# Masking the half product of a triangular inverse on VectorE, and copying the grown inverses on ScalarE, in the recurrence of a two-block model

## The chip, the cores and the metric

The kernel runs on one core of a Trainium2 chip. The metric is the device time of one execution in microseconds (us); the kernel before has a median of 2863.74 us over three runs (2863.36 to 2864.04). The core has five engines with a queue each, which run side by side and wait for one another by semaphores: TensorE (PE; its weight loads are shown apart as PEld), VectorE (DVE), ScalarE (ACT), GpSimd (POOL) and SyncE (SP, which here only starts transfers). Matmul results go to PSUM, in banks of 512 columns of four bytes; all else lies in SBUF.

## The reference, cut to what matters

The program computes two transformer blocks one after the other. The change touches one part of the second block, a linear recurrence over 768 tokens with eight heads of 64 channels and two directions (a delta rule with decay, as in RWKV). In the reference it is a scan over tokens; what it computes for one head and direction is

```
for t in tokens:                       # S: 64 x 64 state of one head and direction
    S = S * decay[t] + (S @ a[t]) * b[t]^T + v[t] * k[t]^T
    y[t] = S @ r[t]
```

The kernel does it in chunks of 64 tokens. Inside a chunk the term `S @ a[t]` couples every token with all earlier ones through a strictly lower triangular 64 x 64 matrix N (the masked product of a and b), so that the inverse of I - N is needed: 16 such inverses per chunk (8 heads, 2 directions), one after the other for 12 chunks. The rest of the two blocks (projections, three kinds of attention, experts, norms) is left out here.

## The kernel before, in words

The recurrence is the stage `Wkv` (line 2029). Its 12 steps (`STEPS`, one chunk each) follow each other strictly, since the state goes from one to the next. Each engine has its own function in the stage (`tensor`, `scalar`, `vector`, `gpsimd`), and its instructions run in the order in which that function writes them; the engines meet through counted semaphores (`self.at(name, n, i)` is the i-th event of that name in step n). On TensorE the first 11 steps are one loop whose waits compare with registers, which are raised after each wait by an instruction of their own (`wait`, line 2192, `reg_add`); the last step is written out with constants.

The inverse is built by doubling. `x` holds the 16 inverses of the diagonal blocks found so far, `xt` the same turned (transposed); they begin as identity with the first products in blocks of two, and in five levels (`LEVELS`) the blocks grow from 2 to 64. The 16 matrices of 64 x 64 lie in one tile of 128 x 512, and each operation on them is 32 matmuls of 64 x 64 on TensorE, or one instruction of 128 x 512 on another engine. A level is

```
half        psum 6,7 = lo^T x          lo: the part of N that joins two blocks at this level (32 matmuls, L2211)
copy        t1 = psum 6,7              ScalarE, L2373, "level_half_copied"
grow        psum 4,5 = xt^T t1         32 matmuls, L2224 (not in the last level)
add         x = x + psum 4,5           VectorE, L2468, "level_added"
grow_turned psum 3 = t1^T xt           32 matmuls, L2232
add         xt = xt + psum 3           VectorE, L2471, "level_added"
```

`lo` for each level is the product of `lt` (N, masked once per step by VectorE) and a constant mask `joins`; GpSimd makes it, one level or two ahead, in two buffers (L2556, "level_blocks"). The next `half` waits for the grown `x` and for `lo`.

Between `half` and `grow` TensorE is given other work of the step: `gram(2)` in level 0 (L2161), `w_from_state` in level 1, half of `w_from_keys` in levels 2 and 3, and `y_from_state` in level 4 (L2258). After level 4 come the first products of the next step (`first_grams`, two times L2161), `u` (L2307), `turned_gram`, `y_from_keys` (L2266), the state (L2317, L2321) and the output (L2325); then the next step begins with transposes (L2184) and `key_grams` (L2169).

VectorE in a step: two masks on the key products (L2460), one on the last gram (L2420), the additions of the levels, and between them pieces of the next step: `removal` (L2407, after level 1 and after level 2; the first waits for the exponentials "exps"), `replacement` (L2416, after level 3), `reading` (L2412, after `y_from_state`), `low` (L2420 and L2427, the mask on N and the first `x` of the next step), `new_keys` (L2402), `up` (L2433), then the state and the outputs. ScalarE in a step: three copies of transposes (L2369), a copy per level (L2373), and behind the copies of levels 0 to 3 `decays` (L2347), `growths` (L2353, which gives "exps"), `scaled` (four times L2360) and the copy of w (L2382, "w_copied", for which `y_from_state` waits); last the copy of u (L2384). GpSimd: `lo`, `key_totals` (L2541), `keyed` (L2511, L2514), the identity presets of `x` and `xt` (L2518), and `more_factors` (L2535), for which the transposes of the next step wait.

Of the kernel before, what the change touches and what calls it, by code (L numbers as in the profile page):

```python
# [2028 lines left out]
class Wkv(Stage):  # L2029
# [7 lines left out]
    def __init__(self, k, w, y, ksum):  # L2037
# [4 lines left out]
        for name, per in (("exps", 1), ("keyed", 1), ("read", 1), ("keys_scaled", 1), ("new_keys", 1), ("factors", 1), ("more_factors", 1),  # L2042
                          ("key_totals", 1), ("grams", 3), ("tokens", 3), ("token_rows", 3), ("more_grams", 1), ("last_grams", 1),
                          ("presets", 2), ("masked", 3), ("more_masked", 2), ("level_blocks", self.LEVELS),
                          ("level_half", self.LEVELS), ("level_half_copied", self.LEVELS), ("level_summed", sums),
                          ("level_added", sums), ("w_summed", 4), ("w_copied", 1), ("u_summed", 1), ("u_copied", 1),
# [4 lines left out]
             "level_blocks": tuple(range(5)), "level_half_copied": tuple(range(5)), "level_added": tuple(range(9)),  # L2051
# [82 lines left out]

    def by_rows(self, first):

        return self.kern.psum[:, first:first + 2, 0:256].rearrange("p r (a m) -> p a r m", a=2)
# [5 lines left out]
    def tensor(self, pe):  # L2143
# [59 lines left out]
        def step(n, more):  # L2203
            def half(lv):
                if lv:
                    wait("level_added", n, self.sum_of(lv - 1, 0))
                else:
                    wait("token_rows", n, 1)
                wait("level_blocks", n, lv)
                for c, e, d in units:  # L2210
                    last = t.matmul(bank_of(6, d, c, e, self.home(c, d)), self.plain(w.lo[lv % 2], c, e, d), self.plain(w.x, c, e, d),  # L2211
                                    start=True, stop=True)
                last.then_inc(self.sem("level_half"), 1)

            def ready(lv):
                wait("level_half_copied", n, lv)
                if lv:
                    wait("level_added", n, self.sum_of(lv - 1, 1))
# [3 lines left out]
            def grow(lv):  # L2222
                for c, e, d in units:
                    last = t.matmul(bank_of(4, self.home(c, d), c, e, d), self.turned(w.xt, c, e, d), self.turned(w.t1, c, e, d),  # L2224
# [3 lines left out]
            def grow_turned(lv):  # L2228
                if lv == 0:
                    wait("more_masked", n, 0)  # L2230
                for c, e, d in units:
                    last = t.matmul(self.turned(psum[:, 3, :], c, e, d), self.turned(w.t1, c, e, d), self.turned(w.xt, c, e, d),  # L2232
# [72 lines left out]
            wait("level_added", n, self.sum_of(last_lv, 1))  # L2305
# [34 lines left out]
    def scalar(self, act):  # L2340
# [25 lines left out]
        def step(n):  # L2366
# [25 lines left out]
    def vector(self, dve):  # L2392
# [29 lines left out]
        def low(n):  # L2422
            dve.wait_ge(*self.at("grams", n, 0))
            dve.wait_ge(*self.at("grams", n, 1))
            mask(0, w.lt, w.strict).then_inc(self.sem("masked"), 1)
            dve.wait_ge(*self.at("presets", n, 0))
            v.copy_predicated(out=self.four(w.x), mask=spread(w.first_low.bitcast(I32)),  # L2427
                              data=self.by_head(*self.GRAMS[1])).then_inc(self.sem("masked"), 1)

        def up(n):  # L2430
# [3 lines left out]
                              data=self.by_head(*self.TURNED_GRAM)).then_inc(self.sem("masked"), 1)  # L2434

# [20 lines left out]
        def step(n):  # L2456
# [46 lines left out]
    def gpsimd(self, pool):  # L2503
# [11 lines left out]

        def preset(x):
            eye = w.eye.rearrange("p (a t) -> p a t", a=1).broadcast_to([P, 8, CHUNK])
# [26 lines left out]

        preset_plain(0)
# [3 lines left out]
        for n in range(self.STEPS):  # L2549
            for lv in range(self.LEVELS):  # L2550
                m = w.joins[:, lv * CHUNK:(lv + 1) * CHUNK].rearrange("p (a t) -> p a t", a=1).broadcast_to([P, 8, CHUNK])
# [1624 lines left out]
```

## Time and profile before

| | |
|---|---|
| median of three runs | 2863.74 us |
| the profiled execution | 2863.22 us, of which its trace spans 2861.4 us |
| the stage `Wkv` in it | from about 1347 to 1643 us |
| TensorE busy (matmuls) | 2508.4 us, 88% of the span |
| VectorE busy | 1637.7 us, 57% |
| ScalarE busy | 1215.2 us, 42% |
| GpSimd busy | 426.4 us, 15% |

The shares of the whole span say little about this change, because the stage is a tenth of the span and has its own limits. What is to be read is one step of the recurrence in the timeline: when each engine starts an instruction, how long it takes, and which instruction ended the idle time ahead of it. All steps from the third to the eleventh repeat with the same distances, so one of them (1475 to 1501 us) stands for them.

### The profile page before, as it was taken

How to read it: one execution, taken by the hardware profiler on the slowest of the kernel's cores; microseconds unless marked ns; L12 is line 12 of the kernel's file. 1: busy time of each engine (PE TensorE's matmuls, PEld its weight loads, DVE VectorE, ACT ScalarE, POOL GpSimd, SP SyncE). 2: the span in 40 equal slices, each digit the busy share in tenths (PEclk: the TensorE clock that was granted, in tenths of full speed). 3: DMA queues.
4: the chain of work that ended last, by engine and by line, in shares of the span. 5: the costliest groups of instructions: out<-in, count | busy, mean ns of one | idle time of the engine just before them, and what ended most of it. 6: DMA issues, size and time to landing. Idle time of an engine off the chain costs nothing.

```text
span 2861.4 us, 55427 instructions
## 1 busy us (share of the span) xinstructions
PE 2508.4 (88%) x23264; PEld 1945.2 (68%) x23264; DVE 1637.7 (57%) x2360; ACT 1215.2 (42%) x1740; POOL 426.4 (15%) x412
## 2 busy tenths in 40 slices
PE   6979889999978779997888887899977889988996
PEld 5745577787857436785888765777766656767774
DVE  3655535555442274445566564588965355548895
ACT  2433333222231216424333324278864247446784
POOL 1010001000010020002455401122220030012221
PEclk9978989999999779998999988999988899999997
DMA  4246922222211000100000031199863100017995
GB/s 176 89 154 254 351 87 96 96 88 97 93 61 45 25 0 1 78 16 5 2 0 0 10 139 61 68 385 378 339 263 133 66 1 2 25 70 286 355 345 199
DMA packets 63892, 353.33 MB, mean 123 GB/s; under 512 B 15329, under 2 KB 15345, under 8 KB 27248
## 3 DMA queue, kind: packets, MB, share of 16 engines
q1 hardware_dynamic: 41792, 292.60, 26.9%
q0 software_dynamic: 21936, 58.50, 5.5%
q8 instruction: 109, 1.79, 0.2%
q14 instruction: 55, 0.45, 0.0%
HBM read 344.91 MB, written 36.70 MB: 133 GB/s over the span
## 4 chain that ended last, share of the span: by engine, by line
PE 72%; DVE 8%; ACT 5%; issue 4%; PEld 3%; DVEq 3%; DMA 2%; POOL 1%; POOLq 1%; ACTq 1%; PEldq 1%
PE psum L642 13%; PE psum L436 12%; PE psum L3271 9%; PE psum L3293 4%; PE psum L1187 4%; PE psum L1827 3%; PE psum L1206 3%; PE psum L1197 3%; PE psum L2882 2%; PEld psum L436 2%; PE psum L2232 2%; PE psum L1733 2%; PE psum L2211 1%; PE psum L3236 1%; PE psum L1045 1%
## 5 line engine op out<-in xcount | busy, mean ns | idle before, releaser
L436 PE MATMUL psum<-arena_r 128*128 128x512 f32 (+1 forms) x976 | 312.3, 361 | 4.3 <-DVE weight_slots_r L462 4.2
L642 PE MATMUL psum<-arena_r 128*128 128x512 f32 x704 | 250.8, 397 | 10.8 <-issue 4.0
L436 PE MATMUL psum<-arena_r,weight_slots_r 128*128 128x512 f32 (+1 forms) x696 | 249.1, 358 | 0.0
L457 ACT ACTIVATE arena_r<-weight_slots 128x1024 fp32r<-128x1024 f32 x73 | 76.4, 1057 | 334.5 <-PE psum L436 251.1
L642 PE MATMUL psum<-arena_r,weight_slots_r 128*128 128x512 f32 x528 | 209.1, 396 | 0.0
L436 PEld LDWEIGHTS psum<-arena_r 128*128 128x128 f32 x976 | 179.3, 190 | 36.0 <-issue 4.3
L436 PE MATMUL psum<-h_t_r,arena_r 128*128 128x512 f32 (+1 forms) x528 | 192.7, 365 | 0.0
L3225 DVE TENSOR_TENSOR weight_slots_r<-weight_slots,arena_r 128x2048 fp32r<-128x2048 f32 x78 | 177.6, 2290 | 20.1 <-ACT arena_r L3220 19.7
L3225 DVE TENSOR_TENSOR weight_slots_r<-weight_slots,h_t_r 128x2048 fp32r<-128x2048 f32 x72 | 163.9, 2290 | 20.9 <-ACT h_t_r L3220 20.8
L642 PEld LDWEIGHTS psum<-arena_r 128*128 128x128 f32 x704 | 133.8, 190 | 45.6 <-issue 13.6
L1271 DVE TENSOR_REDUCE stat<-psum 128x1 f32<-128x768 f32 (+1 forms) x112 | 98.7, 881 | 108.1 <-PE psum L1187 107.9
L3271 PE MATMUL psum<-weight_slots_r,arena_r 128*128 128x512 f32 x400 | 157.7, 394 | 0.0
L3220 ACT ACTIVATE arena_r<-weight_slots 128x2048 fp32r<-128x2048 f32 x78 | 148.2, 1919 | 17.4 <-DMA weight_slots<-in_weights 16.7
L436 PEld LDWEIGHTS psum<-arena_r,weight_slots_r 128*128 128x128 f32 x696 | 131.7, 189 | 20.3
L3220 ACT ACTIVATE h_t_r<-weight_slots 128x2048 fp32r<-128x2048 f32 x72 | 136.8, 1920 | 17.4 <-DMA weight_slots<-in_weights 16.9
L3271 PE MATMUL psum<-arena_r 128*128 128x512 f32 x416 | 132.2, 399 | 10.1 <-issue 7.5
L642 PE MATMUL psum<-h_t_r,arena_r 128*128 128x512 f32 x352 | 140.3, 399 | 0.0
L1187 PE MATMUL psum<-arena 64*128 64x384 f32 (+2 forms) x416 | 121.0, 532 | 8.6 <-POOL arena L1237 4.9
L3271 PE MATMUL psum<-h_t_r,arena_r 128*128 128x512 f32 x384 | 122.5, 400 | 5.7 <-issue 5.7
L642 PEld LDWEIGHTS psum<-arena_r,weight_slots_r 128*128 128x128 f32 x528 | 100.2, 190 | 22.6
L462 DVE TENSOR_TENSOR weight_slots_r<-weight_slots,arena_r 128x1024 fp32r<-128x1024 f32 x73 | 88.4, 1219 | 45.2 <-ACT arena_r L457 44.3
L3379 POOL DMA_INDIRECT arena<-h_rows,arena x50 | 71.7, 1435 | 274.1 <-PE psum L3236 190.0
(469 smaller groups left out, 5485.0 us busy)
## 6 DMA issues: line engine op xcount, KB each, us to landing
weight_slots<-in_weights SPq DMA_DIRECT2D x277, 1024.0 KB, 6.8
arena<-y_rows POOLq DMA_DIRECT2D x20, 512.0 KB, 7.9
h_rows<-arena POOLq DMA_DIRECT2D x10, 512.0 KB, 2.9
x_keep<-x_t POOLq DMA_DIRECT2D x1, 3072.0 KB, 9.0
x_t<-x_keep POOLq DMA_DIRECT2D x2, 1536.0 KB, 8.6
x_t<-in_x POOLq DMA_DIRECT2D x1, 2048.0 KB, 9.8
out_x<-x_t SPq DMA_DIRECT2D x1, 2048.0 KB, 7.2
arena<-in_toe POOLq DMA_DIRECT2D x1, 1792.0 KB, 7.3
```

The lines of the kernel that those rows point to most:

```text
L436: last = self.nc.tensor.matmul(self.bank(n), w[:, kt, :], self.operand(part, kt, a, b), start=(i == 0), stop=(i == len(passes) - 1))
L462: self.nc.vector.tensor_tensor(out=self.tile_weights(self.kern.slots_r, t), in0=self.tile_weights(self.kern.slots, t), in1=self.w_hi[:, t ...
L642: last = nc.tensor.matmul(bank, w(p, k), x(q, k), start=(k == j == 0), stop=(k == n - 1 and j == 2))
L1187: last = t_.matmul(s[:, r, a:b], q, key[:, a:b], start=True, stop=True)
L1197: last = t_.transpose(self.turned_bank(u)[:, i * P:(i + 1) * P], self.probs[:, u % 2, i * P:(i + 1) * P], kern.ident)
L1206: last = t_.matmul(self.out_bank()[64 * e:64 * e + 64, :], self.units[u][2](i), self.probs_t[:, u % 4, i * P:(i + 1) * P], start=(i == 0), ...
L1271: v.reduce_max(kern.row_max[:, par], self.score_bank(u), mybir.AxisListType.XY)
L1827: last = self.nc.tensor.matmul(self.bank(n), w, x, start=(i == 0), stop=(i == len(pairs) - 1))
L3220: self.nc.scalar.activation(self.weights(item)[0], x, ACT.Copy).then_inc(self.rounded[0], 1)
L3225: self.nc.vector.tensor_tensor(out=self.kern.slots_r[:, slot, :], in0=self.kern.slots[:, slot, :], in1=hi.bitcast(F32), op=ALU.subtract).t ...
L3271: last = nc.tensor.matmul(ps[t % 2], x[:, t % 2, kt * P:(kt + 1) * P], w[:, k, :], start=(kt == 0 and i == 0), stop=(kt == KT - 1 and i == 2))
L3293: last = nc.tensor.matmul(ps[5 + half], x[:, t % 2, k * P:(k + 1) * P], w[:, k, half * 512:(half + 1) * 512], start=(k == 0 and i == 0), s ...
```

## The change

Three things change in the stage `Wkv`.

The mask moves from an operand to the result. `lt` now holds I on the diagonal beside N (GpSimd writes the identity once, ahead of the stage's first step, and `low` puts N on it by `copy_predicated` in place of the multiplication by the mask). `half` multiplies the whole `lt` with `x`, and VectorE masks the product on its way from PSUM to `t1` with the joining mask of the level, in which the diagonal is now one too (`joined`). So `t1` is I plus what the copy held before, and GpSimd's 60 products, with the buffers `lo` and the wait "level_blocks", are gone.

With I in `t1`, `grow` gives the whole grown `x` and `grow_turned` the whole grown `xt`: there is nothing to add. ScalarE copies both from PSUM ("level_grown"), where VectorE added before. So the copy of a level goes from ScalarE to VectorE, and two additions of a level go from VectorE to ScalarE as copies.

The pieces of other work keep their place in the loops over levels, but stand behind other instructions there.

```diff
-                wait("level_blocks", n, lv)
                 for c, e, d in units:
-                    last = t.matmul(bank_of(6, d, c, e, self.home(c, d)), self.plain(w.lo[lv % 2], c, e, d), self.plain(w.x, c, e, d),
+                    last = t.matmul(bank_of(6, d, c, e, self.home(c, d)), self.plain(w.lt, c, e, d), self.plain(w.x, c, e, d),
                                     start=True, stop=True)
...
             for lv in range(self.LEVELS):
-                act.wait_ge(*self.at("level_half", n, lv))
-                s.activation(self.two(w.t1), self.by_rows(6), ACT.Copy).then_inc(self.sem("level_half_copied"), 1)
+                if lv < self.LEVELS - 1:
+                    act.wait_ge(*self.at("level_summed", n, self.sum_of(lv, 0)))
+                    s.activation(self.two(w.x), self.by_rows(4), ACT.Copy).then_inc(self.sem("level_grown"), 1)
+                act.wait_ge(*self.at("level_summed", n, self.sum_of(lv, 1)))
+                s.activation(w.xt, psum[:, 3, :], ACT.Copy).then_inc(self.sem("level_grown"), 1)
                 if lv == 0 and more:
                     decays(n + 1)
                 if lv == 1 and more:
...
-            mask(0, w.lt, w.strict).then_inc(self.sem("masked"), 1)
             dve.wait_ge(*self.at("presets", n, 0))
+            v.copy_predicated(out=self.four(w.lt), mask=spread(w.strict.bitcast(I32)),
+                              data=self.by_head(*self.GRAMS[0])).then_inc(self.sem("masked"), 1)
...
+        def joined(n, lv):
+            m = w.joins[:, lv * CHUNK:(lv + 1) * CHUNK].rearrange("p (d b t) -> p d b t", d=1, b=1).broadcast_to([P, 2, 4, CHUNK])
+            dve.wait_ge(*self.at("level_half", n, lv))
+            v.tensor_tensor(out=self.squares(w.t1), in0=self.squares_of(6), in1=m, op=ALU.mult).then_inc(
+                self.sem("level_half_masked"), 1)
...
             for lv in range(self.LEVELS):
+                joined(n, lv)
                 if lv == 0:
                     dve.wait_ge(*self.at("last_grams", n))
                     mask(2, w.rbt, w.incl).then_inc(self.sem("more_masked"), 1)
-                if lv < self.LEVELS - 1:
-                    dve.wait_ge(*self.at("level_summed", n, self.sum_of(lv, 0)))
-                    v.tensor_tensor(out=self.two(w.x), in0=self.two(w.x), in1=self.by_rows(4), op=ALU.add).then_inc(
-                        self.sem("level_added"), 1)
-                dve.wait_ge(*self.at("level_summed", n, self.sum_of(lv, 1)))
-                v.tensor_tensor(out=w.xt, in0=w.xt, in1=psum[:, 3, :], op=ALU.add).then_inc(self.sem("level_added"), 1)
                 if lv in (1, 2) and more:
                     if lv == 1:
                         dve.wait_ge(*self.at("exps", n + 1))
...
+        g_.tensor_copy(w.lt.rearrange("p (a t) -> p a t", a=8), eye)
+        pool.drain()
         preset_plain(0)
...
-            for lv in range(self.LEVELS):
...
-                g_.tensor_tensor(out=w.lo[lv % 2].rearrange("p (a t) -> p a t", a=8), in0=w.lt.rearrange("p (a t) -> p a t", a=8),
-                                 in1=m, op=ALU.mult).then_inc(self.sem("level_blocks"), 1)
-                if lv == 1:
-                    key_totals(n)
-                if lv == 2 and n + 1 < self.STEPS:
-                    keyed(n + 1)
+            key_totals(n)
+            if n + 1 < self.STEPS:
+                keyed(n + 1)
...
-        + [twice(joins(2 ** l)) for l in range(1, 6)]
+        + [twice(joins(2 ** l).T + (s == t)) for l in range(1, 6)]
```

How VectorE's queue stands in a step, from the key masks to `replacement` (`arena`, `rstd` and `x_t` are the large tiles in SBUF; in brackets the semaphores that a row waits for). Before:

```order
L2460 TENSOR_TENSOR arena<-psum,x_t 128x512 [waits wkv_more_grams]
L2460 TENSOR_TENSOR arena<-psum,x_t 128x512
L2420 TENSOR_TENSOR arena<-psum,x_t 128x512 [waits wkv_last_grams]
L2468 TENSOR_TENSOR arena<-arena,psum 128x512 [waits wkv_level_summed]
L2471 TENSOR_TENSOR arena<-arena,psum 128x512 [waits wkv_level_summed]
L2468 TENSOR_TENSOR arena<-arena,psum 128x512 [waits wkv_level_summed]
L2471 TENSOR_TENSOR arena<-arena,psum 128x512 [waits wkv_level_summed]
L2407 SCALAR_TENSOR_TENSOR rstd<-x_t,arena 128x4x64 [waits wkv_w_summed,wkv_exps]
L2468 TENSOR_TENSOR arena<-arena,psum 128x512 [waits wkv_level_summed]
```

In the changed kernel, at the same place (line numbers of the changed file: L2481 is the old L2460, L2454 is `joined`, L2434 the old L2420, L2421 `removal`, L2430 `replacement`):

```order
L2481 TENSOR_TENSOR arena<-psum,x_t 128x512 [waits wkv_more_grams]
L2481 TENSOR_TENSOR arena<-psum,x_t 128x512
L2454 TENSOR_TENSOR arena<-psum,x_t 128x512 [waits wkv_level_half]
L2434 TENSOR_TENSOR arena<-psum,x_t 128x512 [waits wkv_last_grams]
L2454 TENSOR_TENSOR arena<-psum,x_t 128x512 [waits wkv_level_half]
L2421 SCALAR_TENSOR_TENSOR rstd<-x_t,arena 128x4x64 [waits wkv_w_summed,wkv_exps]
L2454 TENSOR_TENSOR arena<-psum,x_t 128x512 [waits wkv_level_half]
L2421 SCALAR_TENSOR_TENSOR rstd<-x_t,arena 128x4x64
L2454 TENSOR_TENSOR arena<-psum,x_t 128x512 [waits wkv_level_half]
L2430 TENSOR_TENSOR arena<-arena 128x512 [waits wkv_keyed]
```

The mask of level 0 stands behind the two key masks, and `removal`, which waits for "exps", stands between the masks of levels 1 and 2.

How ScalarE's queue stands over the levels of a step. Before:

```order
L2373 ACTIVATE arena<-psum 128x512 [waits wkv_level_half]
L2353 ACTIVATE arena<-weight_slots 128x512 [waits wkv_more_factors,wkv_factors]
L2373 ACTIVATE arena<-psum 128x512 [waits wkv_level_half]
L2360 ACTIVATE arena<-weight_slots,x_t 128x128 [waits wkv_key_totals]
L2360 ACTIVATE arena<-weight_slots,x_t 128x128 x3
L2373 ACTIVATE arena<-psum 128x512 [waits wkv_level_half]
L2382 ACTIVATE x_t<-psum 128x512 [waits wkv_w_summed]
L2373 ACTIVATE arena<-psum 128x512 [waits wkv_level_half]
```

In the changed kernel, from level 1 on (L2385 copies `x`, L2387 `xt`, L2364 is `growths`, L2371 `scaled`, L2396 the copy of w):

```order
L2385 ACTIVATE arena<-psum 128x512 [waits wkv_level_summed]
L2387 ACTIVATE arena<-psum 128x512 [waits wkv_level_summed]
L2364 ACTIVATE arena<-weight_slots 128x512 [waits wkv_more_factors,wkv_factors]
L2385 ACTIVATE arena<-psum 128x512 [waits wkv_level_summed]
L2387 ACTIVATE arena<-psum 128x512 [waits wkv_level_summed]
L2371 ACTIVATE arena<-weight_slots,x_t 128x128 [waits wkv_key_totals]
L2371 ACTIVATE arena<-weight_slots,x_t 128x128 x3
L2385 ACTIVATE arena<-psum 128x512 [waits wkv_level_summed]
L2387 ACTIVATE arena<-psum 128x512 [waits wkv_level_summed]
L2396 ACTIVATE x_t<-psum 128x512 [waits wkv_w_summed]
L2387 ACTIVATE arena<-psum 128x512 [waits wkv_level_summed]
```

`growths` and the copy of w stand behind the copy of `xt` of their level, which waits for `grow_turned`, where they stood behind the copy of the half product.

## Rows read from the trace of the kernel before

**Rows 1.** Windows, one step: stretch, length, busy PE, PEld, DVE, ACT, POOL, PEclk.

```profile
1482.50:1505.80 23.30, 20.34 (x896) 18.91 (x889) 15.03 (x26) 8.21 (x16) 13.27 (x15) 1.00 0.00 0
```

**Rows 2.** Timeline (start, length, engine, line, operation, idle before): one wait; a step's distance.

```profile
1476.97 0.71 DVE L2427 COPY_PREDICATED arena<-x_t,psum 128x512 f32<-128x512 int32 x1
...
1477.81 0.69 PE L2317 MATMUL psum<-arena 64*64 64x64 f32 x32 [0.55 <-DVE arena L2427]
...
1500.22 0.71 DVE L2427 COPY_PREDICATED arena<-x_t,psum 128x512 f32<-128x512 int32 x1
```

**Rows 3.** Timeline, level 0 of that step and the start of level 1.

```profile
1482.35 0.64 PE L2211 MATMUL psum<-arena 64*64 64x64 f32 x32
...
1482.60 1.29 DVE L2460 TENSOR_TENSOR arena<-psum,x_t 128x512 f32<-128x512 f32 x2 [0.83 <-PE psum L2169]
...
1483.06 0.60 ACT L2373 ACTIVATE arena<-psum 128x512 f32<-128x512 f32 x1 [0.87 <-PE psum L2211]
...
1483.88 0.69 PE L2224 MATMUL psum<-arena 64*64 64x64 f32 x32 [0.42 <-ACT arena L2373]
1484.01 0.69 DVE L2420 TENSOR_TENSOR arena<-psum,x_t 128x512 f32<-128x512 f32 x1
...
1484.37 1.13 PE L2232 MATMUL psum<-arena 64*64 64x64 f32 x32
1484.64 0.69 DVE L2468 TENSOR_TENSOR arena<-arena,psum 128x512 f32<-128x512 f32 x1
...
1485.55 0.69 PE L2211 MATMUL psum<-arena 64*64 64x64 f32 x32
```

**Rows 4.** Timeline, levels 3 and 4 of that step and the start of the next.

```profile
1492.80 0.60 ACT L2373 ACTIVATE arena<-psum 128x512 f32<-128x512 f32 x1 [1.12 <-PE psum L2211]
1493.29 0.59 ACT L2382 ACTIVATE x_t<-psum 128x512 f32<-128x512 f32 x1
...
1493.62 0.69 PE L2224 MATMUL psum<-arena 64*64 64x64 f32 x32 [0.41 <-ACT arena L2373]
...
1495.78 1.13 PE L2258 MATMUL psum<-rstd,arena 64*64 64x64 f32 x32
...
1496.04 0.60 ACT L2373 ACTIVATE arena<-psum 128x512 f32<-128x512 f32 x1 [2.16 <-PE psum L2211]
...
1496.87 1.09 PE L2232 MATMUL psum<-arena 64*64 64x64 f32 x30
...
1498.07 0.69 DVE L2471 TENSOR_TENSOR arena<-arena,psum 128x512 f32<-128x512 f32 x1 [1.49 <-PE psum L2232]
...
1498.26 0.68 PE L2161 MATMUL psum<-arena,rstd 64*64 64x64 f32 x31
1498.67 0.75 DVE L2412 TENSOR_TENSOR rstd<-arena 128x256 f32<-128x256 f32 x2
...
1499.61 0.69 DVE L2420 TENSOR_TENSOR arena<-psum,x_t 128x512 f32<-128x512 f32 x1 [0.19 <-issue]
```

**Rows 5.** Timeline ahead of the first step: VectorE waiting for "exps" alone.

```profile
1349.04 0.61 ACT L2353 ACTIVATE arena<-weight_slots 128x512 f32<-128x512 f32 x1
...
1349.81 0.43 DVE L2407 SCALAR_TENSOR_TENSOR rstd<-x_t,arena 128x256 f32<-128x256 f32 x1 [2.72 <-ACTq L2354]
```

**Rows 6.** Timeline, `scaled` in level 2 of that step.

```profile
1490.04 1.64 ACT L2360 ACTIVATE arena<-weight_slots,x_t 128x128 f32<-128x128 f32 x4
```

**Rows 7.** Timeline, the second step: a pause of TensorE, and GpSimd's product of two steps.

```profile
1382.39 1.27 POOL L2535 TENSOR_TENSOR arena<-arena 128x512 f32<-128x512 f32 x1 [1.08 <-issue]
...
1383.03 0.63 PE L2266 MATMUL psum<-arena 64*64 64x64 f32 x27 [1.89 <-issue]
...
1408.72 1.28 POOL L2535 TENSOR_TENSOR arena<-arena 128x512 f32<-128x512 f32 x1 [1.81 <-issue]
```

**Rows 8.** Windows of half a microsecond behind that pause, columns as in rows 1.

```profile
1383.50:1384.00 0.50, 0.50 (x48) 0.50 (x44) 0.00 (x0) 0.00 (x0) 0.32 (x2) 0.96 0.00 0
...
1387.00:1387.50 0.50, 0.50 (x5) 0.50 (x4) 0.39 (x1) 0.44 (x1) 0.35 (x2) 0.62 0.00 0
```

More of the change, by code:

```diff
@@ L2043, in __init__ @@
                           ("key_totals", 1), ("grams", 3), ("tokens", 3), ("token_rows", 3), ("more_grams", 1), ("last_grams", 1),
[L2044 to L2046 removed]
+                          ("presets", 2), ("masked", 3), ("more_masked", 2), ("level_half", self.LEVELS), ("level_half_masked", self.LEVELS), ("level_summed", sums),
+                          ("level_grown", sums), ("w_summed", 4), ("w_copied", 1), ("u_summed", 1), ("u_copied", 1),
                           ("state_summed", 1), ("outputs", 1), ("state", 2), ("y_added", 1)):
@@ L2050 @@
     TURNS = {"factors": (1,), "more_factors": (0,), "y_added": (-1,), "masked": (2, 4), "read": (0,), "token_rows": (1, 2),
-             "level_blocks": tuple(range(5)), "level_half_copied": tuple(range(5)), "level_added": tuple(range(9)),
+             "level_half_masked": tuple(range(5)), "level_grown": tuple(range(9)),
              "state": (-2,), "more_masked": (0, 1), "w_summed": (0, 1, 3), "w_copied": (0,), "u_copied": (0,)}
@@ L2133, in four, with half_of, squares, squares_of @@
         return x.rearrange("p (b e t) -> p b e t", b=4, e=2)
+    @staticmethod
+    def half_of(x, c, e, d):
+        r, at = 64 * Wkv.home(c, d), d * 256 + c // 2 * P + e * 64
+        return x[r:r + 64, at:at + 64]
+    @staticmethod
+    def squares(x):
+        return x.rearrange("p (d b t) -> p d b t", d=2, b=4)
+    def squares_of(self, first):
+        return self.kern.psum[:, first:first + 2, 0:256].rearrange("p d (b t) -> p d b t", b=4)
     def by_rows(self, first):
@@ L2205, in half @@
                 if lv:
-                    wait("level_added", n, self.sum_of(lv - 1, 0))
+                    wait("level_grown", n, self.sum_of(lv - 1, 0))
                 else:
                     wait("token_rows", n, 1)
-                wait("level_blocks", n, lv)
                 for c, e, d in units:
-                    last = t.matmul(bank_of(6, d, c, e, self.home(c, d)), self.plain(w.lo[lv % 2], c, e, d), self.plain(w.x, c, e, d),
+                    last = t.matmul(bank_of(6, d, c, e, self.home(c, d)), self.plain(w.lt, c, e, d), self.plain(w.x, c, e, d),
                                     start=True, stop=True)
@@ L2215, in ready @@
             def ready(lv):
-                wait("level_half_copied", n, lv)
+                wait("level_half_masked", n, lv)
                 if lv:
-                    wait("level_added", n, self.sum_of(lv - 1, 1))
+                    wait("level_grown", n, self.sum_of(lv - 1, 1))
                 else:
@@ L2223, in grow @@
                 for c, e, d in units:
-                    last = t.matmul(bank_of(4, self.home(c, d), c, e, d), self.turned(w.xt, c, e, d), self.turned(w.t1, c, e, d),
+                    last = t.matmul(bank_of(4, self.home(c, d), c, e, d), self.turned(w.xt, c, e, d), self.half_of(w.t1, c, e, d),
                                     start=True, stop=True)
@@ L2231, in grow_turned @@
                 for c, e, d in units:
-                    last = t.matmul(self.turned(psum[:, 3, :], c, e, d), self.turned(w.t1, c, e, d), self.turned(w.xt, c, e, d),
+                    last = t.matmul(self.turned(psum[:, 3, :], c, e, d), self.half_of(w.t1, c, e, d), self.turned(w.xt, c, e, d),
                                     start=True, stop=True)
@@ L2304, in step @@
                 first_grams(n, 1)
-            wait("level_added", n, self.sum_of(last_lv, 1))
+            wait("level_grown", n, self.sum_of(last_lv, 1))
             for c, e, d in units:
@@ L2514, in keyed @@
                 g_.tensor_copy(self.quads(w.vc)[:, :, d, :], self.nat(w.v, n, d))
+        eye = w.eye.rearrange("p (a t) -> p a t", a=1).broadcast_to([P, 8, CHUNK])
         def preset(x):
-            eye = w.eye.rearrange("p (a t) -> p a t", a=1).broadcast_to([P, 8, CHUNK])
             g_.tensor_copy(x.rearrange("p (a t) -> p a t", a=8), eye).then_inc(self.sem("presets"), 1)
@@ L3748, in block_two @@
         sq_flat = quads.rearrange("p a b -> p (a b)")
-        w.lt, w.x, w.xt, w.t1, lo0, lo1 = (sq_flat[:, 512 * i:512 * (i + 1)] for i in range(6))
-        w.lo = (lo0, lo1)
+        w.lt, w.x, w.xt, w.t1 = (sq_flat[:, 512 * i:512 * (i + 1)] for i in range(4))
         WkvPrep(self, w, y, ksum, rw[:, 12, :], rw[:, 14, :])
```

5 lines of the change are left out of this document (removed).

## The prediction

> **What bounds the kernel now.** The page says that TensorE is busy 88% of the span, but the change touches only the recurrence, so I went to the timeline of one step. A window over a step shows TensorE busy for 20.34 of 23.30 us at full clock (1.00 is 2.4 GHz), VectorE 15.03, ScalarE 8.21, GpSimd 13.27 [rows 1]. No engine is full, so the step is a chain, and what counts is which wait ends last. The step repeats every 23.25 us (1500.22 - 1476.97) [rows 2].
>
> The timeline of level 0 gives the hand-over times, and the reader should take these from it [rows 3]. From the end of matmuls to ScalarE or VectorE it takes 0.07 us (1482.99 to 1483.06, 1484.57 to 1484.64). From the end of ScalarE to the matmuls that wait for it 0.22 (1483.66 to 1483.88), and from VectorE's addition to the next half product also 0.22 (1485.33 to 1485.55). Both places have two waits, each with its register instruction. Where one wait stands alone the hand-over takes 0.13 (1477.68 to 1477.81) [rows 2].
>
> So a level costs 0.69 (half) + 0.07 + 0.60 (copy) + 0.22 to the start of grow, then 0.69 + 0.07 + 0.69 (addition) + 0.22 to the next half: 1.58 + 1.67 = 3.25 us. The chain runs over the copy and the addition of x. The matmuls of the other sum (1.13 us, started 0.49 behind grow) lie beside the addition. At the step's end it runs over the last addition on VectorE (1498.07), reading (1498.67, two in 0.75) and low (1499.61): the grams for low had been done at 1498.94, so VectorE was late, not TensorE [rows 4].
>
> **The change part by part, in the times of that step.**
>
> *GpSimd's products go.* They are much of its 13.27 us, but nobody waits for them: each half product is released by VectorE's addition, as above. Gain on the chain: nothing, except the wait itself, which is counted below. key_totals moves ahead, beside VectorE's last work of the step, and VectorE has 0.83 us idle there to hide a delay [rows 3]; beyond that it would be paid in full.
>
> *The mask in level 0 stands behind the two key masks.* These run from 1482.60 to 1483.89, and VectorE's next instruction starts at 1484.01, while ScalarE could copy at 1483.06 [rows 3]. The mask is an operation like L2420 there (PSUM times a mask, 128 x 512, 0.69 us). It ends at 1484.70, and grow starts 0.22 later at 1484.92 in place of 1483.88: **+1.04**. A gain is excluded here, because the queue's order is fixed and the key masks need grams that come no earlier.
>
> *Each level.* The mask takes 0.69 where the copy took 0.60: +0.09 from half to grow. From grow to the next half it is now 0.69 + 0.07 + 0.60 + 0.13 = 1.49, for one wait is gone and a copy replaces the addition: -0.18 against 1.67. Could TensorE itself be late then? The second gram starts 1.39 behind the start of the last sum (1498.26 - 1496.87) [rows 4] with the first gram in between, and the next block follows a block of 32 by 0.49 (1483.88 to 1484.37) [rows 3]. So a sum holds the next block up for 0.90, and 0.49 + 0.90 = 1.39 is below 1.49. The ends for this term are -0.05 (no overlap with the tail of 1.13) and -0.18; I take -0.18. Half of level 1 is then at +0.86, grow at +0.95, half of level 2 at +0.77.
>
> *The wait for "exps" between the masks of levels 1 and 2.* removal stands ahead of the mask of level 2 and waits for growths, which now stands behind the copy of xt of level 1. Grow of level 1 was at 1485.55 + 1.58 = 1487.13, and is now at 1488.08. The other sum ends 0.49 + 1.13 later at 1489.70, the copy of xt starts at 1489.77, and ScalarE's next instruction 0.49 behind it (1492.80 to 1493.29) [rows 4], at 1490.26. It takes 0.61, and from its end to removal it is 0.16 where VectorE waits for nothing else [rows 5]: 1491.03. The next instruction follows 0.34 later, at 1491.37. Without this the mask could start at 1490.33 (half at 1488.80 + 0.77, then 0.69 + 0.07). The wait costs **+1.04**, and grow of level 2 stands at 0.86 + 1.04 = +1.90. Behind removal are queued only the masks, and TensorE waits for those.
>
> *Levels 2 and 3.* Half of level 3 is at +1.72, grow at +1.81. ScalarE's scaled takes 1.64 us [rows 6] behind the copy of xt of level 2 and ends some 0.1 us before the copy of x of level 3 is wanted. So it is hidden, barely; if not, it costs those tenths.
>
> *The copy of w.* It stood behind the copy of level 3 (1493.29) and now stands behind the copy of xt, thus behind grow_turned. Grow of level 3 is at 1493.62 + 1.81 = 1495.43, grow_turned ends 1.62 later, the copy of xt starts at 1497.12 and that of w at 1497.61, ending at 1498.20. With one wait, y_from_state starts at 1498.33 in place of 1495.78: +2.55 [rows 4]. grow_turned of level 4 had waited for its copy (1496.64 + 0.22); now it follows y_from_state, whose matmuls take the same 1.13, by 0.90, at 1499.23: **+2.36** (between 2.36 and 2.55).
>
> *The tail.* VectorE has no last addition any more. reading can start at 1498.33 + 1.13 + 0.07 and is done by 1500.3, and low waits for the grams alone: 1500.62 + 0.68 + 0.07, some 0.02 more for its further wait, 1501.39 in place of 1499.61. So of 2.36 some 0.58 come back: **+1.78**. Its first operation becomes a predicated copy, of which the trace has 0.71 for 0.69: +0.02. The chain behind low is unchanged.
>
> *Sum.* +1.80 a step, for 11 steps 19.8. The last step has no growths and its waits are constants: 1.04 for the first mask and some 0.9 for w, 1.9 in all. The identity written ahead is one copy on GpSimd, in idle time. 21.7 us on the profiled execution's 2863.22 are 2884.9, and with the median 0.5 above it **2885.4**.
>
> **TensorE's clock is the cost that the sum leaves out.** TensorE's pause ahead of grow grows from 0.42 us [rows 3] to about 1.46 in level 0 and 1.5 in level 2. In the second step of the trace TensorE paused for 1.89 us [rows 7], and about 1 us later the granted clock fell from 1.00 to 0.50 (2.4 to 1.2 GHz) and stayed there for 3.4 us (from 0.96 of a full window at 1383.5 and 0.62 at 1387.0) [rows 8]. That step took 26.33 us in place of 23.25 (1408.72 - 1382.39) [rows 7]. Pauses of 0.42 leave it at 1.00 [rows 1]. The new pauses lie between, nearer to the long one. The Trainium skill, "TensorE: Matmul & The Clock Gate", section "HAM oscillation — how this bites in real kernels", says that waits between short runs of matmuls can send TensorE back to the lower clock in every tile of a loop. It would speak against this change; the trace agrees in its one such pause. A fall costs about half of 3.4 us, 1.7, where all of the stretch is matmul on the chain; 3.1, the excess of that step with its pause, is the upper end.
>
> **The rivals.**
>
> 1. *The clock falls in many steps.* By 1.7 a fall, in half of the 12 steps: +10, about 2895; in all: +20, 2905. For it: the two long pauses in each step. Against it: each pause is shorter than the one that was followed by a fall, and both have dense work around them. Chance 0.2.
>
> 2. *Only one of the two waits of 1.04 is paid* (growths or the key masks come a microsecond earlier than I have them, so that VectorE is free when the half product is done). 21.7 - 11.4 gives 10.3, about 2874. Against it: both follow from the order of a queue. Chance 0.11.
>
> 3. *The waits go but for one.* Where one wait of about 1 us stays, it eats the gain in the tail and the levels (next point), and the time is 2863 to 2866. Chance 0.04.
>
> 4. *Faster, by the freed tail.* In the step's tail VectorE is 0.60 us late today (grams at 1498.94 + 0.07, low at 1499.61), and its last addition leaves; four levels give 0.09 each. That is 0.96 a step, 11.5 in all: 2852. It decides from the point where VectorE is free at 1483.06 for the first mask (it is at 1484.01), the exponentials come 1.04 earlier and the copy of w 0.9 earlier. All three would have to hold. Chance 0.03.
>
> **How the numbers follow.** My forecast has 0.62, with its own bounds: the levels' term from -0.05 to -0.18 (four times 11 steps, up to 5.7 more), the 0.19 behind y_from_state (2.1 more), the thin cover of scaled: 2883 to 2893. The range takes in rival 2 at its lower end and rival 1 up to a fall in somewhat over half of the steps: 2874 to 2898. Left out are rivals 3 and 4 and the upper part of rival 1, together under 0.2. A measurement of this kernel can tell about 0.2% (5.7 us) from no change. Forecast, rivals 1 and 2 are slower by more: 0.93. Same: 0.04. Faster: 0.03.
>
> **What would show it.** In the timeline of a step of the changed kernel: the first mask about 0.1 us behind the key masks, and TensorE idle for about 1.4 us ahead of grow in level 0; removal idle until ScalarE's queue releases it, and a second pause ahead of grow in level 2; the copy of w directly ahead of y_from_state; low released by the grams. GpSimd's product L2535 should come every 25.05 us. I am wrong if the step stays below 24 us (a wait is covered that I charge), if half products start more than 0.2 us behind the copy of x, or if the granted clock of the stage falls below 1.00 in its middle steps.

## The result, and the profile after

The changed kernel takes 2878.34 us in the median of seven runs (2871.68 to 2883.58), beside 2862.1 for the kernel before on the same chip (2852.14 to 2864.04, seven runs). The ratio is 1.0063 with a 95% interval of 1.0046 to 1.0081, that is 18.0 us more (13.2 to 23.2). The difference of the medians is 16.2. The prediction was 2885.4, or 21.7 us more, with a range of 2874 to 2898.

The profiled execution took 2874.59 us. These are the first lines of its page:

```profile
span 2872.5 us, 55308 instructions
...
PE 2492.6 (87%) x23264; PEld 1935.6 (67%) x23264; DVE 1607.6 (56%) x2312; ACT 1245.5 (43%) x1788; POOL 348.4 (12%) x353
```

GpSimd's busy time went from 426.4 to 348.4 us and VectorE's from 1637.7 to 1607.6; ScalarE's rose from 1215.2 to 1245.5. The kernel has less work and takes longer, so again the step has to be read and not the shares. The timeline of one middle step of the changed kernel answers to [rows 2 to 4] (start, length, engine, line, operation, idle time before and what ended it). L2552 is GpSimd's product that was L2535, L2481 the key masks, L2454 `joined`, L2235 grow, L2222 half, L2385 and L2387 the copies of x and xt, L2364 growths, L2421 removal, L2371 scaled, L2396 the copy of w, L2269 y_from_state, L2243 grow_turned (in level 4 the last sum), L2440 `low`:

```profile
1480.27 1.28 POOL L2552 TENSOR_TENSOR arena<-arena 128x512 f32<-128x512 f32 x1 [1.06 <-issue]
...
1484.38 1.29 DVE L2481 TENSOR_TENSOR arena<-psum,x_t 128x512 f32<-128x512 f32 x2 [1.08 <-PE psum L2181]
...
1485.79 0.69 DVE L2454 TENSOR_TENSOR arena<-psum,x_t 128x512 f32<-128x512 f32 x1
...
1486.71 0.69 PE L2235 MATMUL psum<-arena 64*64 64x64 f32 x32 [1.47 <-DVE arena L2454]
...
1487.46 0.60 ACT L2385 ACTIVATE arena<-psum 128x512 f32<-128x512 f32 x1 [3.48 <-PE psum L2235]
...
1488.18 0.69 PE L2222 MATMUL psum<-arena 64*64 64x64 f32 x32
...
1489.86 0.69 PE L2235 MATMUL psum<-arena 64*64 64x64 f32 x32 [0.51 <-DVE arena L2454]
...
1492.02 0.62 ACT L2364 ACTIVATE arena<-weight_slots 128x512 f32<-128x512 f32 x1
...
1492.69 0.43 DVE L2421 SCALAR_TENSOR_TENSOR rstd<-x_t,arena 128x256 f32<-128x256 f32 x1 [3.07 <-ACTq L2365]
...
1493.04 0.68 DVE L2454 TENSOR_TENSOR arena<-psum,x_t 128x512 f32<-128x512 f32 x1
...
1493.95 0.69 PE L2235 MATMUL psum<-arena 64*64 64x64 f32 x32 [1.47 <-DVE arena L2454]
...
1496.11 1.64 ACT L2371 ACTIVATE arena<-weight_slots,x_t 128x128 f32<-128x128 f32 x4
...
1497.10 0.69 PE L2235 MATMUL psum<-arena 64*64 64x64 f32 x32 [0.51 <-DVE arena L2454]
...
1497.85 0.60 ACT L2385 ACTIVATE arena<-psum 128x512 f32<-128x512 f32 x1
...
1498.77 0.60 ACT L2387 ACTIVATE arena<-psum 128x512 f32<-128x512 f32 x1 [0.32 <-PE psum L2243]
1499.26 0.59 ACT L2396 ACTIVATE x_t<-psum 128x512 f32<-128x512 f32 x1
...
1499.98 1.15 PE L2269 MATMUL psum<-rstd,arena 64*64 64x64 f32 x32 [0.71 <-ACT x_t L2396]
...
1500.93 1.07 PE L2243 MATMUL psum<-arena 64*64 64x64 f32 x30
...
1503.12 0.76 DVE L2440 COPY_PREDICATED arena<-x_t,psum 128x512 f32<-128x512 int32 x1 [1.19 <-PE psum L2173]
...
1505.32 1.28 POOL L2552 TENSOR_TENSOR arena<-arena 128x512 f32<-128x512 f32 x1 [1.07 <-issue]
```

The step is 25.05 us (1505.32 - 1480.27), where it was 23.25 [rows 2]. The three new waits stand in brackets. Ahead of grow TensorE now idles 1.47 us in levels 0 and 2, and 0.51 in levels 1 and 3, where it was 0.42 in level 0 and 0.41 in level 3 [rows 3, 4]. removal has waited 3.07 us for ScalarE's queue. y_from_state has waited 0.71 us for the copy of w. `low` is released by the grams (1.19 us idle), not by VectorE's own queue.

Where the profiled span's 11.1 us come from is told by GpSimd's product, once in each step (L2535 before, L2552 after). Its nine middle distances sum to 209.27 us before and 225.40 after: +16.13, or 1.79 a step. The two steps ahead of them took 28.95 and 26.33 us and now take 27.65 and 25.73: -1.90. The last step, from its product to the last `decayed` (a product on VectorE ahead of the key masks and at the stage's end, L2445 before, L2466 after), took 25.32 and takes 26.43: +1.11. The first of these products starts 1.69 us earlier, and what follows the stage takes 2.55 less. Of the change only GpSimd's copy of the identity (0.61 us) lies there, ahead of that product.

### The profile page after: what moved, and what is told of

It reads as the page before. It is cut to its first block, busy times and chain, and to the rows that moved or that the text cites. A ratio compares the mean times of both kernels' runs of the same rounds, so it can differ in the third digit from the quotient of the medians.

```text
span 2872.5 us, 55308 instructions
## 1 busy us (share of the span) xinstructions
PE 2492.6 (87%) x23264; PEld 1935.6 (67%) x23264; DVE 1607.6 (56%) x2312; ACT 1245.5 (43%) x1788; POOL 348.4 (12%) x353
## 3 DMA queue, kind: packets, MB, share of 16 engines
q8 instruction: 109, 1.79, 0.2%
## 4 chain that ended last, share of the span: by engine, by line
PE 72%; DVE 9%; ACT 5%; issue 4%; PEld 3%; DVEq 3%; DMA 2%; ACTq 1%; POOL 1%; POOLq 1%; PEldq 0%
PE psum L642 13%; PE psum L436 12%; PE psum L3281 9%; PE psum L3303 4%; PE psum L1187 4%; PE psum L1827 3%; PE psum L1206 3%; PE psum L1197 3%; PE psum L2892 2%; PEld psum L436 2%; PE psum L2243 2%; PE psum L1733 2%; PE psum L3246 1%; PE psum L418 1%; PE psum L1045 1%
## 5 line engine op out<-in xcount | busy, mean ns | idle before, releaser
L436 PEld LDWEIGHTS psum<-h_t_r,arena_r 128*128 128x128 f32 x528 | 99.2, 188 | 16.2 <-issue 0.5
```

The lines of the kernel that those rows point to most:

```text
L436: last = self.nc.tensor.matmul(self.bank(n), w[:, kt, :], self.operand(part, kt, a, b), start=(i == 0), stop=(i == len(passes) - 1))
```

## The experiments

**The theory** is that of the prediction. The step is a chain over the four engines, and the change puts three waits on it, each by the place of an instruction in an in-order queue: the mask of level 0 behind the key masks, the mask of level 2 behind removal and thus behind growths, and y_from_state behind the copy of w, which now stands behind the copy of xt. **The rival** is that the time comes from elsewhere (a load, the clock), or that another wait lies close behind each of these, so that moving one instruction gives little or nothing back. The measure is the distance of GpSimd's product in the middle steps, which repeats to 0.02 us; the runs' total is given beside it.

### The kernel before, once more

No edit; the kernel before among the others.

> The kernel before, once more. Theory of the step: twelve steps, 23.25 us apart from the fourth on, as in the first trace, and a total that differs from the first trace's only ahead of and behind the middle steps (by up to some 5 us). Rival, that the middle steps themselves vary from run to run: a distance other than 23.25 by more than 0.1 us.

Its middle steps take 23.25 us again, its median is 2858.75, and the ratio is 0.9995 (0.9979 to 1.0011). Single runs of this kernel lie between 2850.7 and 2866.7 us. The first two distances differ between two executions of the same instructions: 28.97 and 24.71 us here, 28.95 and 26.33 in the profile of before. The pause of 1.89 us in the second step [rows 7] is here one of 1.34, and behind it the granted clock stays at 1.00. The last step differs too: from its product to the last `decayed` it takes 24.54 us here and took 25.32. The spans of the two profiles lie 10.6 us apart (2850.8 and 2861.4), twice what was expected; 7.7 of it has passed before the first product. So a middle step is a sharp measure, and the first two and the last are not.

### growths in level 0

ScalarE computes growths of the next step right behind its decays, one level earlier:

```
                 if lv == 0 and more:
                     decays(n + 1)
-                if lv == 1 and more:
                     growths(n + 1)
```

> The changed kernel with the exponentials growths on ScalarE behind decays in level 0, in place of level 1. Theory, that VectorE's removal waits for them and holds the mask of level 2 by 1.04 us: removal has no idle time that ScalarE ends, TensorE's pause ahead of grow in level 2 falls from 1.47 to about 0.5 us, and the step from 25.04 to 24.0 us; the total falls by about 11 us. Rival, that another wait stands right behind it (the copy of xt, the work on TensorE): the step stays above 24.6 us.

The step is 24.09 us. From the timeline: two products, removal, and grow of level 2.

```profile
1476.60 1.28 POOL L2551 TENSOR_TENSOR arena<-arena 128x512 f32<-128x512 f32 x1 [1.06 <-issue]
...
1486.40 0.43 DVE L2420 SCALAR_TENSOR_TENSOR rstd<-x_t,arena 128x256 f32<-128x256 f32 x1 [0.43 <-ACTq L2365]
...
1489.34 0.69 PE L2235 MATMUL psum<-arena 64*64 64x64 f32 x32 [0.52 <-DVE arena L2453]
...
1500.69 1.28 POOL L2551 TENSOR_TENSOR arena<-arena 128x512 f32<-128x512 f32 x1 [1.06 <-issue]
```

removal still waits for ScalarE, but 0.43 us in place of 3.07, and at a time at which no half product is ready. TensorE's pause ahead of grow in level 2 is back to 0.52. The step gives back 0.96 us, close to the whole wait. In the total that is 2866.89 us, with a ratio to the kernel before of 1.0026 (1.0011 to 1.0042). The wait for "exps" is shown to be on the chain.

### The copy of w ahead of that of xt

```
+                if lv == 3:
+                    act.wait_ge(*self.at("w_summed", n, 2))
+                    s.activation(self.four(w.wv), ...)
                 act.wait_ge(*self.at("level_summed", n, self.sum_of(lv, 1)))
                 s.activation(w.xt, psum[:, 3, :], ACT.Copy)...
...
-                if lv == 3:
-                    act.wait_ge(*self.at("w_summed", n, 2))
-                    s.activation(self.four(w.wv), ...)
```

> The changed kernel with ScalarE's copy of w between the copies of x and xt in level 3, in place of behind both. Theory, that y_from_state waits for that copy and pushes the last sum and the grams of the next step: y_from_state starts 0.9 us earlier, the last sum then waits for its mask and starts 0.7 us earlier, and the step falls from 25.04 to 24.35 us; the total by about 8 us. Rival, that the step's tail is bound by VectorE's reading and low and hides the delay: the step stays within 0.2 us of 25.04.

The step is 24.40 us. Two products, the copy of w, and y_from_state in the timeline:

```profile
1480.88 1.28 POOL L2552 TENSOR_TENSOR arena<-arena 128x512 f32<-128x512 f32 x1 [1.06 <-issue]
...
1498.99 0.59 ACT L2388 ACTIVATE x_t<-psum 128x512 f32<-128x512 f32 x1
...
1499.71 1.15 PE L2269 MATMUL psum<-rstd,arena 64*64 64x64 f32 x32
...
1505.28 1.28 POOL L2552 TENSOR_TENSOR arena<-arena 128x512 f32<-128x512 f32 x1 [1.07 <-issue]
```

y_from_state has no idle time in brackets any more: it follows half of level 4 directly. The step gives back 0.65 us (2871.69 us, ratio 1.0036, 1.0020 to 1.0051). So the place of the copy of w is worth 0.65. The 2.36 that the prediction has for the last sum holds, besides, how late the step already was ahead of that copy.

### The mask of level 0 between the key masks

```
             for i, (dst, m) in enumerate(((w.lkt, w.strict), (w.rkt, w.incl))):
                 v.tensor_tensor(out=self.four(dst), in0=self.key_grams(i), ...)
+                if i == 0:
+                    joined(n, 0)
...
             for lv in range(self.LEVELS):
-                joined(n, lv)
+                if lv:
+                    joined(n, lv)
```

> The changed kernel with VectorE's mask of level 0 between the two key masks, in place of behind both. Theory, that grow of level 0 waits for that mask: it starts 0.8 us earlier, the second key mask then holds grow_turned by 0.1 us, and the step falls from 25.04 to about 24.25 us; the total by about 9 us. Rival, that grow_turned, which needs both key masks, becomes the bound of the level: the step falls by less than 0.4 us.

The step is 24.23 us (2869.41 us in four runs, ratio 1.0042, 1.0025 to 1.0059). The first key mask, the mask, grow, and two products:

```profile
1480.66 1.28 POOL L2555 TENSOR_TENSOR arena<-arena 128x512 f32<-128x512 f32 x1 [1.07 <-issue]
...
1484.78 0.69 DVE L2481 TENSOR_TENSOR arena<-psum,x_t 128x512 f32<-128x512 f32 x1 [0.50 <-PE psum L2181]
...
1485.38 0.68 DVE L2454 TENSOR_TENSOR arena<-psum,x_t 128x512 f32<-128x512 f32 x1
...
1486.29 0.69 PE L2235 MATMUL psum<-arena 64*64 64x64 f32 x32 [0.66 <-DVE arena L2454]
...
1504.89 1.27 POOL L2555 TENSOR_TENSOR arena<-arena 128x512 f32<-128x512 f32 x1 [1.06 <-issue]
```

The pause ahead of grow in level 0 falls from 1.47 to 0.66, and the step by 0.82. The second key mask, now behind the mask, holds grow_turned by some 0.05 us and not by 0.1, and the chain not at all: grow of level 1 follows that of level 0 by 3.15 us, as after the change. The wait behind the key masks is shown to be on the chain too; some 0.15 us of it remain (0.66 against the 0.51 of levels 1 and 3), because one key mask still stands ahead.

### All three moves together

> The changed kernel with all three moves together: growths in level 0, the copy of w between the copies of x and xt, the mask of level 0 between the two key masks. Theory, that the three waits are separate links of one chain and that what is left is the gain of the levels and of the tail: the gains add up, 0.95 + 0.64 + 0.81 = 2.40 us, the step falls to 22.64 us, below the 23.25 of the kernel before, and the total lies some 7 us below the kernel before. Rival, that they cover one another: the step stays above 23.0 us, and the total is that of the kernel before or above it.

The step is 22.62 us. The three gains apart sum to 0.96 + 0.65 + 0.82 = 2.43, and 25.05 - 2.43 = 22.62: they add up, so none of the three waits hides another. removal, two products, and grow of level 0:

```profile
1464.51 1.28 POOL L2554 TENSOR_TENSOR arena<-arena 128x512 f32<-128x512 f32 x1 [1.06 <-issue]
...
1473.56 0.42 DVE L2420 SCALAR_TENSOR_TENSOR rstd<-x_t,arena 128x256 f32<-128x256 f32 x1 [0.50 <-ACTq L2365]
...
1487.13 1.29 POOL L2554 TENSOR_TENSOR arena<-arena 128x512 f32<-128x512 f32 x1 [1.07 <-issue]
...
1492.76 0.69 PE L2235 MATMUL psum<-arena 64*64 64x64 f32 x32 [0.65 <-DVE arena L2453]
```

This is faster than both kernels: 2852.88 us in the median of eleven runs, and 0.9969 of the kernel before (0.9955 to 0.9982), by that ratio 8.9 us less (5.1 to 12.9). The idea of the change is worth 0.63 us a step; the order in which it was written cost 2.43.

### The kernel before without GpSimd's products

The 60 products and the wait for them are taken out, and half multiplies the unmasked `lt`; so this kernel leaves the masking of the levels out. Nothing else is changed: ScalarE copies, VectorE adds.

```
-                wait("level_blocks", n, lv)
...
-  t.matmul(bank_of(6, ...), self.plain(w.lo[lv % 2], c, e, d), ...)
+  t.matmul(bank_of(6, ...), self.plain(w.lt, c, e, d), ...)
...
-  for lv in range(self.LEVELS): ... g_.tensor_tensor(out=w.lo[lv % 2]...) ...
+  key_totals(n); keyed(n + 1)
```

> The kernel before with GpSimd's 60 masked products left out, and with them the wait of each half product for them; the half product takes the unmasked matrix, so the inverses are not those of the reference. Theory, that only the register instruction of the wait stood on the chain, 0.09 us in four levels: the step falls from 23.25 to 22.9 us. Rival, that GpSimd's products also slowed VectorE's work on the chain through shared access to SBUF: the step falls below 22.7 us.

The step is 22.87 us, 0.38 less, or 0.095 for each of the four half products behind an addition (2852.65 us, ratio 0.9979, 0.9965 to 0.9993). Two products, the addition of x (L2467) and the half product behind it:

```profile
1468.22 1.28 POOL L2534 TENSOR_TENSOR arena<-arena 128x512 f32<-128x512 f32 x1 [1.46 <-issue]
...
1474.40 0.69 DVE L2467 TENSOR_TENSOR arena<-arena,psum 128x512 f32<-128x512 f32 x1
...
1475.22 0.69 PE L2210 MATMUL psum<-arena 64*64 64x64 f32 x32
...
1491.11 1.28 POOL L2534 TENSOR_TENSOR arena<-arena 128x512 f32<-128x512 f32 x1 [1.46 <-issue]
```

From the end of the addition (1475.09) to the half product it is 0.13 us, where it was 0.22 with two waits [rows 3]. So the products themselves were not on the chain; only the second wait was, for 0.09 us each. These 0.38 us are more than half of the 0.63 that the change gives once its three instructions are moved.

### growths twice

The first of the rivals, the clock, didn't show in the changed kernel. This run makes the pause ahead of grow in level 2 longer, by computing growths of the next step twice:

```
         def growths(n):
             ...
+            if n:
+                s.activation(w.en..., self.ordered(w.sums, n), ACT.Exp, scale=rate)
+                act.drain()
             s.activation(w.en..., self.ordered(w.sums, n), ACT.Exp, scale=rate)
```

> The changed kernel with the exponentials growths computed twice in each step, one behind the other. Theory, that they stand on the chain at full length: removal, the mask of level 2 and grow come 0.6 to 0.75 us later, and the step takes 25.65 to 25.8 us while the granted clock stays at 1.00. Rival, that a pause of TensorE of some 2.1 us ahead of grow in level 2 lowers the granted clock: stretches of 0.50 in some of the steps, and these 1.5 to 3 us longer than their neighbours.

One run, 2899.08 us. Three products, and grow of level 2 in two steps that follow one another:

```profile
1489.83 1.29 POOL L2555 TENSOR_TENSOR arena<-arena 128x512 f32<-128x512 f32 x1 [1.07 <-issue]
...
1504.20 0.69 PE L2235 MATMUL psum<-arena 64*64 64x64 f32 x32 [2.17 <-DVE arena L2457]
...
1515.57 1.28 POOL L2555 TENSOR_TENSOR arena<-arena 128x512 f32<-128x512 f32 x1 [1.07 <-issue]
...
1529.95 1.09 PE L2235 MATMUL psum<-arena 64*64 64x64 f32 x32 [2.17 <-DVE arena L2457]
...
1542.78 1.28 POOL L2555 TENSOR_TENSOR arena<-arena 128x512 f32<-128x512 f32 x1 [1.07 <-issue]
```

And windows around the two pauses (stretch, length, busy PE, PEld, DVE, ACT, POOL, then the granted clock, 1.00 being 2.4 GHz, and last the DMA's share and GB/s):

```profile
1502.00:1504.00 2.00, 0.04 (x2) 0.00 (x0) 1.05 (x3) 0.82 (x2) 0.00 (x0) 1.00 0.00 0
1504.00:1507.50 3.50, 2.79 (x121) 2.71 (x125) 1.38 (x3) 2.23 (x5) 0.00 (x0) 1.00 0.00 0
...
1528.00:1530.00 2.00, 0.05 (x4) 0.08 (x5) 1.30 (x3) 0.63 (x1) 0.00 (x0) 1.00 0.00 0
1530.00:1533.50 3.50, 3.50 (x102) 3.50 (x104) 0.06 (x1) 1.32 (x3) 0.00 (x0) 0.51 0.00 0
```

The first of these two steps takes 25.74 us, 0.69 more than 25.05: the added exponentials (0.62 and the drain) stand on the chain in full, as the theory has it. In the second, the same pause of 2.17 us is followed by 0.51 of the clock, the 32 matmuls of grow take 1.09 in place of 0.69, and the step takes 27.21. Of the eleven steps with this pause (2.10 us in the first, 2.17 in the others), eight were followed by such a stretch. Those eight take 26.91 us in the mean (80.37 from 1409.46 to 1489.83 for three, 134.91 from 1515.57 to 1650.48 for five), so one costs 1.17 (0.94 to 1.47), less than the 1.5 to 3 expected. Both theories are right in kind, and neither alone gives the 2899 us. Together, 11 times 0.69 and 8 times 1.17 on 2878.34, they give 2895.3; the other 3.8 lie within the spread of single runs.

## Why the prediction was right, point by point

The step was priced at 25.05 us and takes 25.05. Its parts can be compared where they start. The key masks start 1.78 us later in the step shown than in that of before (1484.38 against 1482.60 [rows 3]); with 1.78 taken off, the measured starts stand beside the predicted ones:

| start of | predicted | measured |
|---|---|---|
| grow of level 0 | 1484.92 | 1484.93 |
| grow of level 1 | 1488.08 | 1488.08 |
| mask of level 2 | 1491.37 | 1491.26 |
| grow of level 3 | 1495.43 | 1495.32 |
| copy of w | 1497.61 | 1497.48 |
| y_from_state | 1498.33 | 1498.20 |
| `low` | 1501.39 | 1501.34 |

**The key masks**: 1.04 predicted, 1.05 measured, and shown on the chain by the run with the mask between them.

**The levels**: grow to grow took 3.15 us where nothing else delays it (1489.86 - 1486.71, and 1497.10 - 1493.95), against 3.25 before; -0.09 a level was predicted. Half of level 1 starts 0.12 us behind the copy of x (1488.06 to 1488.18), under the 0.2 that would have spoken against the sum. That a wait less is worth 0.09 was shown on the kernel before.

**The wait for "exps"**: 1.04 predicted, 0.94 measured (grow of level 2 follows that of level 1 by 4.09 us, 1493.95 - 1489.86, and not by 3.15). growths started where it was expected (1492.02 - 1.78 = 1490.24, predicted 1490.26), but removal followed its end by 0.05 us (1492.64 to 1492.69) and not by the 0.16 that was taken from [rows 5], the one place of the trace ahead of the loop. This is the one term of the step that was off by more than 0.05. Part of it comes back further on: the last sum followed y_from_state by 0.95 and not 0.90 (1500.93 - 1499.98), and the predicated copy takes 0.76 and not 0.71.

**scaled** stayed hidden, barely, as predicted: it ends at 1497.75, and the copy of x of level 3 starts at 1497.85, 0.06 us behind grow, as in level 0 (1487.40 to 1487.46). **The tail**: `low` waits for the grams, as predicted; the copy of w costs 0.65 net of it.

**The last step** isn't settled: 1.9 was predicted, and it takes 1.11 more than in the profile of before (26.43 against 25.32), but 1.89 more than in the other profile of that kernel (24.54). The first mask costs its microsecond there too (from the product to grow of level 0 it is 5.17 and 5.19 us in the two profiles of before, and 6.22 after). What differs is the way from there to the last sum: 12.95 and 12.14 us before, 13.07 after. In the first profile TensorE stops for 0.23 and 0.34 us within grow_turned of levels 2 and 3, with no wait that the trace shows. What the levels and the copy of w are worth in this step can't be told from one execution of each.

**The first two steps** were priced as middle steps, +3.6, and show -1.90 in the profile. What they cost in the mean stays open, since they differ between executions of one kernel (53.68 us for the two in one profile of the kernel before, 55.28 in the other). The granted clock differs there: over the first step it is 0.83 in both profiles of before and 0.95 after; over the second it is 0.94 in one of them (the fall of [rows 8]), 1.00 in the other, and 1.00 after. So the -1.90 is no gain of the change that is shown. With 1.79 for each of them, 11 x 1.79 + 1.11 = 20.8 us, or 21.6 with the 1.89; both lie in the measured interval of 13.2 to 23.2.

**The total** of 2885.4 is 7 us above the 2878.34. Of these, 1.6 come from the kernel before, whose median was 2863.74 in the first runs and 2862.1 beside the changed one; 3.7 are the 21.7 against the ratio's 18.0, which is within the interval; the remaining 1.8 is that the two medians lie only 16.2 apart. The prediction gave its own forecast 2883 to 2893, and six of the seven runs lie below that: the sum of a step was right, but the total was held by the range only because that was drawn wider, for rivals 1 and 2, of which neither happened. That much of the hit is luck.

**The rivals.** The clock didn't fall: windows over the second step and over the nine middle steps of the changed kernel have

```profile
1380.00:1405.00 25.00, 19.91 (x893) 18.80 (x887) 11.71 (x22) 10.72 (x20) 5.53 (x9) 1.00 0.00 1
1405.00:1630.00 225.00, 177.00 (x7872) 168.09 (x7867) 112.46 (x198) 95.57 (x180) 56.78 (x81) 1.00 0.00 0
```

1.00 in all of them, with pauses of 1.47 us twice a step. The mechanism is real all the same, as the run with growths twice showed, at a price of 1.17 us and not 1.7. Rivals 2 and 3, in which waits go unpaid, fall with the two runs that gave 0.96 and 0.82 back. Rival 4, faster, named the three conditions under which the change wins, and they are the three moves: with them the step is 22.62, 0.63 less than before, where 0.96 was worked out. Of the missing 0.33, 0.23 lies ahead of grow of level 0 (its pause is 0.65, and was 0.42 [rows 3]). 0.14 of that is the one key mask still ahead, for in levels 1 and 3, with nothing ahead of the mask, the pause is 0.51; the other 0.09 is the mask being longer than the copy, which the 0.96 counts in four of the five levels. The dearer predicated copies are some 0.06; 0.04 is not assigned.

## What to carry to other kernels

When a chain hops between engines, an operation is priced by what stands ahead of it in its new engine's queue, not by its length: here a mask of 0.69 us for a copy of 0.60 cost 0.09 a level, which one wait less and a copy in place of an addition paid back twice over (grow to the next half 1.67 us in [rows 3], 1.47 after), and the instructions that it, growths and the copy of w came to stand behind cost 2.43 us a step. So before moving work to another engine, write down each queue in order and the time at which the head of the chain is ready; if something that nobody waits for stands there, move that. One register wait less on a matmul block was worth 0.09 us here; the run that shows it alone left the masking out, so that a correct kernel can save it without moving anything is not shown.

## What of the hardware was not expected

**The clock.** A pause of 1.47 us twice a step left the granted clock at 1.00 in all middle steps. A pause of 1.89 once was followed by half the clock [rows 7, 8], pauses of 2.17 (one of 2.10) by half the clock in eight steps of eleven, so the same pause in the same program was followed by both levels, 2.4 and 1.2 GHz. I had priced a fall by the length of the one in the second step of before, at 1.7, and it cost 1.17. The Trainium skill, "TensorE: Matmul & The Clock Gate", section "HAM oscillation — how this bites in real kernels", says that waits between short runs of matmuls can bring the lower clock back in every tile of a loop; the trace agrees for growths twice in eight of eleven steps, and has no such fall in the middle steps of the changed kernel.

**VectorE beside GpSimd.** `decayed`, a product of two operands in SBUF, has two durations in one kernel, and so has GpSimd's key_totals beside it. From the timeline of the kernel with the three moves, two steps that follow one another:

```profile
1465.97 1.60 POOL L2560 TENSOR_TENSOR h_t<-h_t,arena 128x256 f32<-128x256 f32 x2 [0.18 <-issue]
...
1466.86 1.26 DVE L2465 TENSOR_TENSOR arena<-arena 128x512 f32<-128x512 f32 x1 [0.17 <-issue]
...
1488.60 2.16 POOL L2560 TENSOR_TENSOR h_t<-h_t,arena 128x256 f32<-128x256 f32 x2 [0.18 <-issue]
...
1489.48 0.69 DVE L2465 TENSOR_TENSOR arena<-arena 128x512 f32<-128x512 f32 x1 [0.17 <-issue]
```

Either VectorE pays (1.26 in place of 0.69) or GpSimd does (2.16 in place of 1.60), 0.57 and 0.56 us. The Trainium skill, "SBUF — State Buffer", section "Who interferes with whom", says that a VectorE instruction with two inputs in SBUF contends with a GpSimd instruction that reads SBUF; the trace agrees. It costs the step nothing here, because the key masks behind `decayed` wait for TensorE's grams in either case: VectorE is idle ahead of them for 0.51 us in the first of these steps and 1.08 in the second.
